# Four instead of eight resident state buffers in the mLSTM layer of a two-layer decoder step, with five small reorderings

## The edit

The mLSTM keeps four state buffers, each used twice in a head: batches 0 to 3 are loaded ahead of the head's chunks, batches 4 to 7 each after the new state of the batch four places earlier is made. ScalarE fills the normaliser column of batches 4 to 7 inside the batch stage. The rows 0 to 2 of hT are restored in one transfer ahead of the last head's batch stage, rows 3 and 4 after it. Beside that, the output transposes of the last FFN pass go behind units 5 to 7 instead of 4 to 6, and ScalarE's copies go behind its work on units 6 and 7 instead of ahead of its work on units 5 to 7; one VectorE weight split moves ahead of a convolution tap; the mixing of the second attention block moves ahead of the previous head's root; and one ScalarE step at a layer boundary moves.

```diff
--- before.py
+++ after.py
@@ -865,7 +865,7 @@
             if b == 0 and g == 0:
                 dve.wait_ge(x_moved, 32)
             if b and g == 0:
-                dve.wait_ge(restored, (48, 128, 176)[b - 1])
+                dve.wait_ge(restored, (48, 112, 160)[b - 1])
             for j in range(4):
                 for k in (2 * j, 2 * j + 1):
                     col = GN(*NORMS[b][0]) + k
@@ -894,7 +894,7 @@
 
         PASS_ACT = ((2, 2, 1, 0, 1, 2, 2, 1), (2, 2, 1, 2, 1, 1, 1, 1))
         PASS_DVE = ((3, 2, 0, 0, 0, 2, 2, 1), (3, 2, 0, 0, 2, 1, 1, 1))
-        SUM_AT, OUT_AT = (4, 3), 4
+        SUM_AT = (4, 3)
 
         def woven(chunk, fill, between):
 
@@ -962,8 +962,8 @@
                         pe_sum(pe, 3 * b + g - 1)
                     if g and b < 3 and i == SUM_AT[b]:
                         pe_part_sums(pe, 3 * b + g - 1)
-                    if b == 3 and g and i >= OUT_AT:
-                        pe_outputs(pe, g - 1, i - OUT_AT)
+                    if b == 3 and g and i >= 5:
+                        pe_outputs(pe, g - 1, i - 5)
 
         def pe_short_passes(pe):
 
@@ -1050,9 +1050,8 @@
             steps(a, 2)
             steps(units_[2], 2)
             steps(a, 2)
-            steps(c, 1)
             steps(b, 2)
-            steps(c, 1)
+            steps(c, 2)
             steps(b, 2)
             steps(c, 2)
             steps(b, 4)
@@ -1368,11 +1367,11 @@
             for g in (1, 2):
                 host, chain_, outs = act_last_units(act, 3, g), act_chain(act, 3, g - 1), act_outputs(act, g - 1)
                 for i in range(KD):
-                    if i > OUT_AT:
-                        next(outs, None)
                     next(host)
                     if i == 0:
                         next(chain_)
+                    if i >= 6:
+                        next(outs)
                 for _ in outs:
                     pass
             next(act_chain(act, 3, 2))
@@ -1524,6 +1523,7 @@
             for n in range(VISITS[v0].units[0], VISITS[v1_].units[-1] + 1):
                 v, g, x = UNITS[n].visit, UNITS[n].g, ps[:, UNITS[n].bank, :]
                 h, m = (v - CXB) // 3 if v >= CXB else v // 3, v % 3
+                splits_lo(dve, n)
                 if v >= CXB and m == 2 and g == 0:
                     chain.sync()
                     chain.mark(dve.tensor_copy(conv_new[:, h, 0:2], conv_p_in[:, SEQ:SEQ + 2]))
@@ -1531,7 +1531,6 @@
                                                conv_s_in[:, :, 4:6]))
                     tap(h, 0)
                 yield
-                splits_lo(dve, n)
                 if later is not None:
                     low(later)
                     later = None
@@ -1802,12 +1801,12 @@
                 dve.wait_ge(vk_t, 5 * h + j + 3)
                 dve.tensor_copy(k_nat[:, 512 * j:512 * j + 512], ps[:, 4 + j, :]).then_inc(k_ev, 1)
             yield
+            dve_mixed(dve, chain, h, 1)
             if h:
                 dve_tail_root(dve, chain, h - 1)
             dve.wait_ge(vk_t, 5 * h + 5)
             dve.wait_ge(v_ev, 3 * h + 3)
             dve.tensor_copy(kv_s_nat[0][:, h, :], ps[0:TS, 4, P:2 * P]).then_inc(k_ev, 1)
-            dve_mixed(dve, chain, h, 1)
             if h == HEADS - 1:
                 dve_queries(dve, chain)
             yield
@@ -2111,8 +2110,9 @@
         junk = spare[:, 64:64 + MLD]
         sd = dec = m_bc
         m_row, i_row, e_row = (hT[0:HEADS, k, :] for k in range(3))
-        cs = [hT[:, (0, 1, 3, 4)[i // 2], 2 * ML1 * (i % 2):2 * ML1 * (i % 2 + 1)].rearrange("p (k e) -> p k e", k=2)
-              for i in range(NB)]
+        CSL = 4
+        cs = [hT[:, 3 + i // 2, 2 * ML1 * (i % 2):2 * ML1 * (i % 2 + 1)].rearrange("p (k e) -> p k e", k=2)
+              for i in range(CSL)]
         cs_new = [hT[:, 5, 2 * ML1 * i:2 * ML1 * (i + 1)].rearrange("p (k e) -> p k e", k=2) for i in range(2)]
         q_pad = hT[:, 6, 0:2 * 288].rearrange("p (k n) -> p k n", k=2)
         wk_b = [hT[0:TG, 7, MLD * i:MLD * (i + 1)] for i in range(2)]
@@ -2150,7 +2150,7 @@
         st_done, dx_ready, dec_ready, sd_ready, qi_ready = (sem(n) for n in ("st_done", "dx_ready", "dec_ready",
                                                                              "sd_ready", "qi_ready"))
         up_done, state_ready, num_done = sem("up_done"), sem("state_ready"), sem("num_done")
-        cs_loaded, nc_ready, wkb_ready = [sem(f"cs_loaded{i}") for i in range(NB // 2)], sem("nc_ready"), sem("wkb_ready")
+        cs_loaded, nc_ready, wkb_ready = [sem(f"cs_loaded{i}") for i in range(CSL)], sem("nc_ready"), sem("wkb_ready")
         inter_done = sem("inter_done")
         ups_done, cs_ready, cs_stored = sem("ups_done"), sem("cs_ready"), [sem("cs_stored0"), sem("cs_stored1")]
         state_stored, n_made, n_t = sem("state_stored"), sem("n_made"), sem("n_t")
@@ -2364,9 +2364,10 @@
 
             def normaliser(b):
 
-                act.wait_ge(inter_done, NB * h)
-                act.wait_ge(cs_ready, NB * h)
-                act.activation(cs[b][:, :, MLD:ML1], n_h[:, b, :].rearrange("p (k a) -> p k a", a=1).to_broadcast(
+                used = NB * h + (b - CSL + 1 if b >= CSL else 0)
+                act.wait_ge(inter_done, used)
+                act.wait_ge(cs_ready, used)
+                act.activation(cs[b % CSL][:, :, MLD:ML1], n_h[:, b, :].rearrange("p (k a) -> p k a", a=1).to_broadcast(
                     [P, 2, ML1 - MLD]), ACT.Copy).then_inc(nc_ready, 1)
 
             def statistics(c):
@@ -2393,7 +2394,7 @@
                 tokens(t, hc)
                 yield
             act.wait_ge(selh_ready, h + 1)
-            for b in range(NB):
+            for b in range(CSL):
                 normaliser(b)
             yield
             for c in range(8):
@@ -2406,6 +2407,8 @@
                 if b == 3:
                     act.wait_ge(mr_in, 2 * h + 1)
                     act.activation(roots[:, 1, 0:8], roots[:, 0, 0:8], ACT.Abs_reciprocal_sqrt).then_inc(mr_out, 1)
+                if 1 <= b <= NB - CSL:
+                    normaliser(b - 1 + CSL)
                 yield
             yield
             statistics(8)
@@ -2470,12 +2473,13 @@
 
             def batches(b):
 
-                pe.wait_ge(cs_loaded[b // 2], 32 * (h + 1))
+                for r_ in range(2):
+                    pe.wait_ge(cs_loaded[(b + r_) % CSL], 16 * (NB // CSL * h + (b + r_) // CSL + 1))
                 pe.wait_ge(nc_ready, NB * h + b + 2)
                 for k in range(2):
                     for r_ in range(2):
                         ins = pe.matmul(ps[TS * r_:TS * (r_ + 1), 0, 0:ML1], q_pad[:, k, TS * (b + r_):TS * (b + r_ + 1)],
-                                        cs[b + r_][:, k, :], start=False, stop=(b == NB - 2 and k == 1),
+                                        cs[(b + r_) % CSL][:, k, :], start=False, stop=(b == NB - 2 and k == 1),
                                         skip_group_check=True)
                         if k:
                             ins.then_inc(inter_done, 1)
@@ -2618,7 +2622,7 @@
             def batch_state(b):
                 dve.wait_ge(ups_done, NB * h + b + 1)
                 dve.wait_ge(cs_stored[b % 2], 16 * (NB // 2 * h + b // 2))
-                dve.scalar_tensor_tensor(cs_new[b % 2], cs[b], d_all[:, h, 8 + b:9 + b],
+                dve.scalar_tensor_tensor(cs_new[b % 2], cs[b % CSL], d_all[:, h, 8 + b:9 + b],
                                          ps[:, 2 + 2 * (b % 2):4 + 2 * (b % 2), 0:ML1], ALU.mult,
                                          ALU.add).then_inc(cs_ready, 1)
                 dve.wait_ge(cs_ready, NB * h + b + 1)
@@ -2864,36 +2868,34 @@
             pool.dma_start(d_all, decays.rearrange("h n -> (h n)").rearrange("(a h n) -> a h n", a=1, h=HEADS)
                            .partition_broadcast(P)).then_inc(i_loaded, 16)
             broadcast(0)
-
-            def state_of(a, b, h):
-                return a[0, b, h:h + 1, :, :].rearrange("a (k p) e -> p (a k) e", p=P)
-
-            def load(b, h):
-                pool.dma_start(cs[b][:, :, 0:MLD], state_of(state_C, b, h)).then_inc(cs_loaded[b // 2], 16)
-            pool.wait_ge(col_t, 1)
-            for b in range(NB):
-                load(b, 0)
-            for h in range(HEADS):
+            for h in range(0, HEADS):
+                def state_of(a, b):
+                    return a[0, b, h:h + 1, :, :].rearrange("a (k p) e -> p (a k) e", p=P)
+
+                def load(b):
+
+                    pool.wait_ge(cs_ready, NB * h + (b - CSL + 1 if b >= CSL else 0))
+                    pool.dma_start(cs[b % CSL][:, :, 0:MLD], state_of(state_C, b)).then_inc(cs_loaded[b % CSL], 16)
+                for b in range(CSL):
+                    load(b)
                 pool.wait_ge(state_ready, 8 * h + 8)
-                pool.dma_start(state_of(C_p, 0, h), state[0][:, :, 0:MLD]).then_inc(state_stored, 16)
```

(13 more changed lines are left out.)

## What the kernel has to compute

```python
def step(carry, xs):                       # mLSTM, one chunk of one head
    c, n, m = carry                        # c: 256 x 256 state, one for each sample and head
    ...
    num = inter[..., None] * jnp.einsum('bhtd,bhde->bhte', qi, c) + jnp.einsum('bhts,bhse->bhte', sqk, vi)
    ...
    c_new = decay[..., None, None] * c + jnp.einsum('bhsd,bhse->bhde', wk, vi)
    n_new = decay[..., None] * n + jnp.sum(wk, axis=2)
    return (c_new, n_new, m_end), h_til

def trunk(...):
    for layer in range(DEPTH):
        u = rmsnorm(h, g[0])
        if layer % 2 == 0:
            mix = mixer_conv_diffattn(u, ...)    # w = p[:, :, 0] - lam * p[:, :, 1], then w @ v
        else:
            mix = mixer_mlstm(u, state_C, ...)
        h = h + rmsnorm(mix, g[1])
        h = h + rmsnorm(swiglu(rmsnorm(h, g[2]), w_gu[layer], w_down[layer]), g[3])
```

## Where the time went without the edit

| | before |
|---|---|
| median of 3 runs (lowest to highest) | 2713.39 us (2713.23 to 2714.55) |
| profiled execution: its time, its span | 2713.39 us, 2711.8 us |
| TensorE matmul busy | 2624.9 us, 97% |
| VectorE, ScalarE, GpSimd busy | 1248.7 us (46%), 1021.7 us (38%), 451.7 us (17%) |
| the chain that ended last, by engine | PE 88%, DVE 6%, ACT 2%, DMA 2%, issue 2% |
| mean DMA rate | 98 GB/s |

### Profiler output for the unedited kernel

One profiled execution on the slowest core, in us unless ns is written; L12 is line 12 of the kernel. 1 busy time (PEld: TensorE's weight loads), 2 busy tenths in 40 slices (PEclk: granted clock), 3 DMA queues, 4 the chain that ended last, 5 costly groups with the idle time before them and its releaser, 6 DMA issues.

```text
span 2711.8 us, 49478 instructions
## 1 busy us (share of the span) xinstructions
PE 2624.9 (97%) x20215; PEld 1875.8 (69%) x20215; DVE 1248.7 (46%) x2064; ACT 1021.7 (38%) x1886; POOL 451.7 (17%) x513
## 2 busy tenths in 40 slices
PE   8999899999999999999999999999999999999997
PEld 5666666655688668886566666667656886788765
DVE  5555532326744214445653444344477441144454
ACT  4454422225444213433443232324355441244332
POOL 4000023222122002212201011110101220122121
PEclk9999999999999999999999999999999999999998
DMA  7211369761211311134435232332412121111442
GB/s 250 61 40 47 102 218 347 242 220 53 74 63 46 87 33 63 63 113 117 116 82 94 53 94 64 82 85 65 150 51 69 63 59 59 32 63 48 141 132 86
DMA packets 257660, 266.15 MB, mean 98 GB/s; under 512 B 10668, under 2 KB 217810, under 8 KB 256796
## 3 DMA queue, kind: packets, MB, share of 16 engines
q1 hardware_dynamic: 231772, 166.10, 22.0%
q0 software_dynamic: 25088, 94.79, 9.9%
q10 hardware_dynamic: 576, 2.10, 0.2%
HBM read 227.45 MB, written 35.50 MB: 97 GB/s over the span
## 4 chain that ended last, share of the span: by engine, by line
PE 88%; DVE 6%; ACT 2%; DMA 2%; issue 2%; POOL 0%; DVEq 0%; SPq 0%; ACTq 0%; POOLq 0%
PE ps L371 47%; PE ps L1115 25%; PE ps L1919 2%; PE ps L1907 1%; PE ps L1605 1%; PE ps L1958 1%; PE ps L1684 1%; PE ps L2454 1%; DVE arena L872 1%; PE ps L2434 1%; PE ps L2468 1%; DMA out<-hT 1%; DVE hT L876 1%; DVE w_split L344 1%; PE ps L1670 1%
## 5 line engine op out<-in xcount | busy, mean ns | idle before, releaser
L371 PE MATMUL ps<-u,w_split 128*128 128x352 f16 (+1 forms) x4752 | 752.2, 315 | 9.9 <-DVE u L736 5.9
L371 PEld LDWEIGHTS ps<-u,w_split 128*128 128x128 f16 (+1 forms) x4752 | 462.3, 98 | 259.7 <-issue 20.3
L371 PE MATMUL ps<-arena,w_split 128*128 128x352 f16 x3663 | 561.7, 314 | 3.7 <-DVE w_split L344 1.5
L371 PEld LDWEIGHTS ps<-arena,w_split 128*128 128x128 f16 x3663 | 358.1, 98 | 201.4 <-issue 9.4
L1115 PE MATMUL ps<-hT,w_split 128*128 128x264 f16 x3456 | 400.6, 276 | 3.2 <-ACT arena L1155 3.2
L1115 PEld LDWEIGHTS ps<-hT,w_split 128*128 128x128 f16 x3456 | 337.7, 98 | 55.0 <-DVE w_split L344 2.1
L344 DVE SCALAR_TENSOR_TENSOR w_split<-w_raw,w_split 128x1024 f16<-128x1024 f32 (+2 forms) x133 | 184.5, 1389 | 290.0 <-ACT w_split L328 289.4
L1115 PE MATMUL ps<-u,w_split 128*128 128x264 f16 x2592 | 303.4, 276 | 0.0
L1115 PEld LDWEIGHTS ps<-u,w_split 128*128 128x128 f16 x2592 | 253.6, 98 | 38.3
L328 ACT ACTIVATE w_split<-w_raw 128x1024 f16<-128x1024 f32 (+2 forms) x133 | 155.7, 1172 | 146.8 <-PE ps L371 99.0
L342 DVE SCALAR_TENSOR_TENSOR w_split<-arena,w_split 128x512 f16<-128x512 f32 x126 | 85.9, 725 | 103.9 <-ACT w_split L322 103.9
(11 more groups left out here) (398 smaller groups left out, 2983.6 us busy)
## 6 DMA issues: line engine op xcount, KB each, us to landing
w_raw<-in_w_down SPq DMA_DIRECT2D x58, 704.0 KB, 4.8
w_raw<-in_w_in SPq DMA_DIRECT2D x56, 512.0 KB, 7.9
arena<-in_w_gu SPq DMA_DIRECT2D x18, 1024.0 KB, 5.2
w_raw<-in_w_gu SPq DMA_DIRECT2D x18, 1024.0 KB, 5.2
hT<-in_cache_k SPq DMA_DIRECT2D x64, 256.0 KB, 4.3
hT<-in_cache_k POOLq DMA_DIRECT2D x64, 256.0 KB, 4.5
hT<-in_cache_v SPq DMA_DIRECT2D x64, 256.0 KB, 5.1
hT<-in_cache_v POOLq DMA_DIRECT2D x64, 256.0 KB, 5.4
```

Source lines behind the costliest of these rows:

```text
L371: ins = pe.matmul(ps[0:m, bank, 0:GW], split_of(v, wp)[:, k * w + col * P:k * w + col * P + m], x[:, xp, k0 + k, cols(g)], start=(k == 0 a ...
```

## Timing with the edit

The kernel now needs 0.88% more time.

The changed kernel takes 2736.98 us in the median (2736.4 to 2741.18, 4 runs) against 2713.72 us for the kernel before in the same comparison: ratio 1.0088, 95% interval 1.0076 to 1.0100, so 23 us slower. The forecast was 12 us slower, 2725.5 us. The profiled execution took 2740.7 us, its span is 2739.1 us, 27.3 us more than before.

What follows compares the result with a forecast made beforehand. TensorE was taken to bound every stage touched, so only its new waits count: state buffers 7 + 1 us, end of the last pass 4 us, VectorE reorderings about even; 12 us slower, 2725.5 us, range 2715 to 2738.

Steps and rivals of the forecast that it cites:

- the main term: mLSTM state buffers: late loads make TensorE wait, counted 7 us, plus 1 us for the hT restore in the last head.
- The reorderings on VectorE: Attention heads: around 1 us either way; mixing moved ahead may remove part of 3.4 us of waits but delays the root.
- The end of the last pass: Last FFN pass: TensorE loses about 2.2 us in each of two groups awaiting ScalarE's copy; counted 4 us in all.
- The waits for loads: mLSTM, batches 6 and 7: TensorE waits about 2.4 us a head, some 9 us in four, counted as 7 us.

## Looking back

### Why the prediction was wrong

The direction was right and the size was half of what was measured: 12 us were forecast and 23 us measured. The main cause of the outcome: each engine runs a fixed list of instructions, and the change moves instructions within the lists of VectorE and ScalarE so that one that TensorE depends on comes later. In three places (the weight split, ScalarE's step, the copies at the end) it stands behind an instruction that itself waits for another engine, and with each of these three alone the kernel is 5 to 12 us slower. In the fourth, the mixing, it stands behind 0.8 us of work. The change of the state buffers, which the forecast took for the main term, costs about 2 us, with an interval that takes in zero. The parts, each made alone on the kernel before:

| part made alone | ratio, 95% interval | forecast, us | measured by the ratio, us |
|---|---|---|---|
| weight split ahead of the step (VectorE) | 1.0044, 1.0026 to 1.0061 | within 1, with the mixing | 11.9 |
| output transposes and copies at the end (TensorE, ScalarE) | 1.0025, 1.0015 to 1.0035 | 4 | 6.8 |
| ScalarE's step at the boundary behind the mLSTM | 1.0019, 1.0010 to 1.0027 | not priced | 5.2 |
| mixing ahead of the root (VectorE) | 1.0013, 1.0004 to 1.0022 | within 1, with the split | 3.5 |
| four state buffers, restores | 1.0007, 0.9998 to 1.0016 | 8 | 1.9 |

The last column is the ratio's excess times 2712.5 us. The column adds up to 29 us against 24 us for the whole change (1.0088); the split alone is the least certain, and everything but the split measured 1.0066, which leaves it 0.22% or some 6 us.

**The reorderings on VectorE were put at 1 us either way, so at nothing in the sum: the step that failed most.** The forecast named the waits that the mixing of the second attention block might remove and the previous head's root that it delays, took the two as about even, and did not mention the move of the weight split. With that move alone the kernel was 6 us slower by TensorE's waits and 12 us by the timing. The split's instruction on VectorE waits for ScalarE's half of the same split, 2.11 us in head 0, and what now stands behind it in the list is the copy of transposed probabilities that TensorE's next product reads. That product waited 1.6 us in each of three heads and 2.7 us in the last, 7.5 us, where it had not waited before. The trace of the kernel before had a hint: there too the split waited for ScalarE, 1.27 us in head 0, but behind the copy. The mixing moved ahead removed none of the 3.4 us of waits that it might have removed (the move of the split did, 2.7 us of them) and delayed the previous head's output, whose waits grew from 4.0 to 6.6 us.

**ScalarE's step at the layer boundary was not in the sum.** One copy that TensorE's sum for column group 2 reads was put behind two squares that wait for VectorE's residual. TensorE's wait there went from 1.5 to 8.3 us, and with that step alone the kernel took 2716.22 us against 2712.51 us. The row of that wait, 1.5 us, stood in the profile before; the question that was not put was how long the copy's new predecessors would themselves wait. The trace of the kernel before has that too: ScalarE idled 3.66 us ahead of the first square and 1.25 us ahead of the second.

**The end of the last pass, where output transposes wait for ScalarE's copies, was put at 4 us and measured 6.8 us (4.1 to 9.5).** The mechanism was right: three waits of 2.1 us, each of them for ScalarE's square of the unit just done and the 1.01 us copy behind it, as computed. By the waits alone the cost is 6.3 - 0.6 - (2.2 - 1.2) = 4.7 us (new waits, less the one there before, less what the last sum waits less), near the forecast and inside the interval. What the traces show beyond it is TensorE's clock. With the whole change, the stretch from 2663 to 2676 us, right behind the wait of the first group, ran at a granted clock of 0.87 of full speed, and eight transposes took 1.82 us, where the same eight took 1.06 us before. TensorE had waited 2.10 us ahead of them. The other two waits of 2.10 us in the same execution were followed by transposes of 1.07 us, so this cost comes behind some waits and not behind others.

**The state buffers were put at 8 us and cost 2 us (0.5 us faster to 4.3 us slower).** The waits for loads came out near the forecast in total, 7.3 us with the buffers alone against 7 us, but partly by luck: some 2.4 us were expected in every head, and the waits were 1.5, 4.8, 0 and 1.1 us, all at the pair of batches 4 and 5 and none at 6 and 7. What failed is that they were added to the time as if TensorE did not wait in this stage already. It waited 3.9 us for the new states, behind stores that landed late, and 3.8 us for the normaliser at the stage's end; with the loads awaited first, of these 7.7 us only 1.0 us stayed. The 7.7 us are one execution's: with the mLSTM untouched and another part changed, the same waits came to 5.0 to 9.1 us, and with four buffers all waits of the stage to 8.2 to 8.6 us, which agrees with a cost of some 2 us.

**The clock was left out of the sum.** Over the whole kernel TensorE was busy 6.3 us longer for the same matmuls, in one profiled execution of each kernel. This stretch of the changed kernel shows it (stretch: us, then busy us and instructions of PE, PEld, DVE, ACT, POOL; then the granted clock, DMA share and GB/s); it is in the sample stage of head 1, behind a wait of 4.84 us:

```profile
1707.00:1716.00 9.00, 9.00 (x39) 4.63 (x40) 4.17 (x13) 0.21 (x1) 3.96 (x6) 0.59 0.36 123
```

TensorE is busy all of the 9 us and yet at 0.59 of its clock. A wait of TensorE can thus cost more than its length. The Trainium skill, page "TensorE: Matmul & The Clock Gate", section "HAM oscillation — how this bites in real kernels", says that a wait can put TensorE back to the lower of its two clocks, so that the work behind it starts slow; this trace agrees, with 1.93 us behind the wait of 4.84 us for matmuls that take 1.07 us elsewhere in the stage.

What stays open is the exact size of the split: 12 us alone by the timing, with an interval from 7 us, and 6 us both by its waits and, roughly, by what its removal gives back. How much of the 6.3 us of slower work belongs to which part is open too: TensorE was busy 2622.5 us with ScalarE's step alone, 2.4 us less than before, although that kernel holds the same wait of 8.3 us.

### What to carry to other kernels

Where each engine runs a fixed list, price a moved instruction by two questions: how long does it wait and run where it now stands, and who soon needs what is pushed behind it. An engine with half of its time idle can still hold up the bottleneck, here VectorE at 46% busy. And a new wait is not added to the time as it stands: subtract the waits in the same stage that it makes shorter, and allow for the lower clock that it may leave behind.

### What the runs showed of the hardware

A state load of 256 KB issued by GpSimd landed 6.0 us after issue in the median of 32 loads with the four buffers alone, but between 3.1 and 12.9 us; in the kernel before the median was 6.0 us too, between 3.2 and 15.4 us. With the whole change the two loads of head 1 that TensorE waited 4.84 us for took 9.3 and 10.4 us. For a load that is due within 10 us of its issue the median alone says too little.
